# First stage of a fused Conformer/attention trunk: two weight tiles run side by side, and GpSimd adds four of the squares

### What does this kernel compute?

```python
def _rmsnorm(x, g):
    xf = x.astype(jnp.float32)
    y = xf * lax.rsqrt(jnp.mean(xf * xf, axis=-1, keepdims=True) + EPS)
    return (y * g.astype(jnp.float32)).astype(x.dtype)

def _conv_module(h, hist, w_pw1, b_pw1, w_dw, b_dw, ln_g, ln_b, w_pw2, b_pw2):
    a = h @ w_pw1 + b_pw1
    glu = a[..., :D_MODEL] * jax.nn.sigmoid(a[..., D_MODEL:])
    ...
    full = jnp.concatenate([hist, glu], axis=1)
    c = jax.nn.silu(_layernorm(_causal_dwconv(full, w_dw, b_dw), ln_g, ln_b))
    return c @ w_pw2 + b_pw2, full[:, -(CONV_WIDTH - 1):]

for i in range(DEPTH):
    h = _rmsnorm(x, norm_mix[i])
    ...
```

### What was edited?

- The transfer of tile 1's weights goes out after the second of four pieces of X rather than after the fourth; unit 1 comes in two halves, each with its own semaphore, the parameters of the convolution between them.
- TensorE: rows 0 to 3 of tile 0 as before; then rows 0 to 3 of tile 1; then both tiles together for rows 4 to 7. The low products come in halves of four rows.
- Squares: row 1 by VectorE, all others by ScalarE. Those of rows 0 to 3 are summed by TensorE one by one as before; those of rows 4 to 7 are added by GpSimd (three additions), and TensorE takes their sum with one product, after the low products.
- The table of the root is loaded first of all. ScalarE's conversion of tile 1's weights comes ahead of row 4, that of unit 1's first half ahead of the root, that of its second half behind it.
- VectorE's conversions to bf16 and its weight splits are interleaved likewise; the low part of unit 1's second tile is made in turn 0 of the loop, between GA and the GLU.

```diff
@@ -153,7 +153,8 @@
 Y_PARTS = ((0, 3), (3, 6), (6, KT))
 ROOTS = (0, "layer norm", 1, 2, 3, 4)
 
-SUMS_AT = [0] + [KT + 2 * i for i in range(len(ROOTS))]
+SINGLE_SUMS = KT // 2
+SUMS_AT = [0] + [SINGLE_SUMS + 1 + 2 * i for i in range(len(ROOTS))]
 
 
 def build(nc, a):
@@ -304,15 +305,13 @@
 
         def square_made(n):
 
-            if n < KT:
-                return (s_sqv, s_sq)[n % 2 == 0], n // 2 + 1
-            return s_sq, n - KT // 2 + 1
+            if n == 1:
+                return s_sqv, 1
+            return s_sq, max(n, 1)
 
         def square_used(n):
 
             norm, m = divmod(n, KT)
-            if norm == 0:
-                return s_sum, n + 1
             if norm == 1 and m < KT - 1:
                 return s_sqd, max(m, 1)
             if m == KT - 1:
@@ -417,6 +416,7 @@
         s_raw = [sem(f"raw_weights_loaded{i}") for i in range(RAWS + 1)]
         s_raw_first = sem("first_raw_weights_loaded")
         s_raw_second = sem("rest_of_first_raw_tile_loaded")
+        s_raw_unit1 = sem("first_tile_of_second_raw_unit_loaded")
         s_hi_first = sem("first_weight_hi_ready")
         s_hi = sem("weight_hi_ready")
         s_lo = sem("weight_lo_ready")
@@ -456,6 +456,7 @@
         s_conv = sem("conv_taken")
         s_sumc = sem("conv_added_up")
         s_sqd = sem("square_added_by_dve")
+        s_sq0 = sem("first_norm_square_added")
         s_mean = sem("first_tile_mean_ready")
         s_m0 = sem("first_tile_mean_taken")
         s_d = sem("conv_shifted")
@@ -549,9 +550,11 @@
                 sp.dma_start(X[:, 2 * i:2 * i + 2, :], a["x"][i]).then_inc(s_x[i], 16)
                 if i == 0:
                     sp.dma_start(RAW[:, 0, FIRST * P:half], a["w_second"]).then_inc(s_raw_second, 16)
-            sp.dma_start(RAW[:, 0, half:2 * half], a["w_third"]).then_inc(s_raw[0], 16)
+                if i == 1:
+                    sp.dma_start(RAW[:, 0, half:2 * half], a["w_third"]).then_inc(s_raw[0], 16)
+            sp.dma_start(RAW[:, 1, 0:half], a["w_pw1"][1][:, 0:half]).then_inc(s_raw_unit1, 16)
             sp.dma_start(PAR[:, PB1:PFW], a["conv_par"]).then_inc(s_par, 16)
-            load(1)
+            sp.dma_start(RAW[:, 1, half:2 * half], a["w_pw1"][1][:, half:2 * half]).then_inc(s_raw[1], 16)
             sp.dma_start(MASK[:, 0:HALO], a["mask_halo"]).then_inc(s_mask_halo, 16)
             sp.dma_start(HS[:, :, :], a["hist"]).then_inc(s_hist, 16)
             load_taps(0)
@@ -643,6 +646,8 @@
                 F_(ROOT[:, 0:n], PS[:, b, 0:n], ACT.Sqrt, bias=EPSC).then_inc(s_root, 1)
 
 
+            act.wait_ge(s_eps, 1)
+            table(ACT.Sqrt)
             act.wait_ge(s_raw_first, 16)
             F_(HI[:, 0, 0:FIRST * P], RAW[:, 0, 0:FIRST * P], ACT.Copy).then_inc(s_hi_first, 1)
             act.wait_ge(s_gains, 16)
@@ -650,19 +655,22 @@
                 if m % 2 == 0:
                     act.wait_ge(s_x[m // 2], 16)
                 F_(HH[:, m, :], X[:, m, :], ACT.Copy, scale=gain(0, m)).then_inc(s_hh, 1)
-                if m % 2 == 0:
-                    square(m, X[:, m, :])
                 if m == 1:
+                    square(0, X[:, 0, :])
                     act.wait_ge(s_raw_second, 16)
                     F_(HI[:, 0, FIRST * P:KT * P], RAW[:, 0, FIRST * P:KT * P], ACT.Copy).then_inc(s_hi, 1)
-            act.wait_ge(s_raw[0], 16)
-            lo, hi = pieces(0)[1]
-            F_(HI[:, 0, lo:hi], RAW[:, 0, lo:hi], ACT.Copy).then_inc(s_hi, 1)
-            act.wait_ge(s_eps, 1)
-            table(ACT.Sqrt)
+                if m == 3:
+                    square(2, X[:, 2, :])
+                    square(3, X[:, 3, :])
+                    act.wait_ge(s_raw[0], 16)
+                    F_(HI[:, 0, KT * P:2 * KT * P], RAW[:, 0, KT * P:2 * KT * P], ACT.Copy).then_inc(s_hi, 1)
+            for m in range(SINGLE_SUMS, KT):
+                square(m, X[:, m, :])
+            act.wait_ge(s_raw_unit1, 16)
+            F_(HI[:, 1, 0:KT * P], RAW[:, 1, 0:KT * P], ACT.Copy).then_inc(s_hi, 1)
             root(0, NX)
-            for u in range(1, AHEAD):
-                split_hi(u)
+            act.wait_ge(s_raw[1], 16)
+            F_(HI[:, 1, KT * P:2 * KT * P], RAW[:, 1, KT * P:2 * KT * P], ACT.Copy).then_inc(s_hi, 1)
 
             def phases(m):
                 act.wait_ge(s_glu, m + 1)
@@ -912,16 +920,17 @@
             dve.wait_ge(s_gains, 16)
             for m in range(KT):
                 h_lo(0, m, m, 0)
-                if m % 2 == 1:
-                    v.tensor_tensor(square_at(m, NX), X[:, m, :], X[:, m, :], ALU.mult).then_inc(s_sqv, 1)
-            for m in range(KT):
+                if m == 1:
+                    v.tensor_tensor(square_at(1, NX), X[:, 1, :], X[:, 1, :], ALU.mult).then_inc(s_sqv, 1)
+                if m == 3:
+                    split_lo(0, 0)
+                    for k in range(KT // 2):
+                        h_bf16(k, 0)
+            split_lo(0, 1)
+            for m in range(KT // 2, KT):
                 h_bf16(m, 0)
-            split_lo(0, 0)
-            split_lo(0, 1)
+            split_lo(1, 0)
             token_scale(0, NX, False)
-            for u in range(1, AHEAD):
-                split_lo(u, 0)
-                split_lo(u, 1)
             dve.wait_ge(s_par, 16)
             dve.wait_ge(s_mask_halo, 16)
 
@@ -1009,6 +1018,8 @@
                 v.tensor_tensor(VA[:, m % 2, :], bank(2 * m, NX), RS[:, 0, :], ALU.mult).then_inc(s_ev, 1)
                 dve.wait_ge(s_mm, 2 * m + 2)
                 v.tensor_tensor(GA[:, m % 2, :], bank(2 * m + 1, NX), RS[:, 0, :], ALU.mult).then_inc(s_ev, 1)
+                if m == 0:
+                    split_lo(1, 1)
                 dve.wait_ge(s_ev, 2 * m + 2)
                 dve.wait_ge(s_sig, m + 1)
                 v.scalar_tensor_tensor(GLU[:, m, :], VA[:, m % 2, :], par(PB1 + m), SG[:, m % 2, :], ALU.add, ALU.mult).then_inc(s_glu0, 1)
@@ -1368,6 +1379,14 @@
             g.memset(EPSC, EPS).then_inc(s_eps, 1)
             g.memset(MEAN, 1.0 / D).then_inc(s_meanc, 1)
 
+            for i, m in enumerate(range(SINGLE_SUMS + 1, KT)):
+                pool.wait_ge(*square_made(m - 1))
+                pool.wait_ge(*square_made(m))
+                if i >= 1:
+                    pool.wait_ge(s_sq0, i)
+                total = square_at(SINGLE_SUMS, NX)
+                g.tensor_tensor(total, total, square_at(m, NX), ALU.add).then_inc(s_sq0, 1)
+
             def add_squares(norm, w, first=1, end=KT - 1):
 
                 if first == 1:
@@ -1627,34 +1646,55 @@
 
             def first_tiles():
 
+                def product(i, k, h):
+                    w = slice((i * KT + k) * P, (i * KT + k + 1) * P)
+                    mm(bank(i, NX), HI[:, 0, w], h[:, k, :], start=k == 0 and h is HH, stop=False)
+
+                def sum_square(k):
+                    pe.wait_ge(*square_made(k))
+                    mm(PS[:, 7, 0:NX], MEAN, square_at(k, NX), start=k == 0, stop=False).then_inc(s_sum, 1)
+
+                def small_products(i, first, end):
+                    pe.wait_ge(*lo_ready(0, i))
+                    for k in range(first, end):
+                        pe.wait_ge(s_hb, k + 1)
+                        w = slice((i * KT + k) * P, (i * KT + k + 1) * P)
+                        last = mm(bank(i, NX), LO[:, 0, w], HB[:, k, :], start=False, stop=k == KT - 1)
+                    if end == KT:
+                        last.then_inc(s_mm, 1)
+
+                half = KT // 2
                 pe.wait_ge(s_hi_first, 1)
                 for k in range(KT):
-                    w = slice(k * P, (k + 1) * P)
                     if k == FIRST:
                         pe.wait_ge(s_hi, 1)
+                    if k == half:
+                        pe.wait_ge(s_hi, 2)
+                        for j in range(half):
+                            product(1, j, HH)
+                            product(1, j, HL)
                     pe.wait_ge(s_hh, k + 1)
-                    mm(bank(0, NX), HI[:, 0, w], HH[:, k, :], start=k == 0, stop=False)
+                    product(0, k, HH)
+                    if k >= half:
+                        product(1, k, HH)
                     if k < 2:
                         warm(1)
                     pe.wait_ge(s_hl, k + 1)
-                    mm(bank(0, NX), HI[:, 0, w], HL[:, k, :], start=False, stop=False)
+                    product(0, k, HL)
+                    if k >= half:
+                        product(1, k, HL)
                     if k == 1:
                         pe.wait_ge(s_meanc, 1)
-                    if k >= 1:
-                        add_square(k - 1, NX)
-                add_square(KT - 1, NX)
-                pe.wait_ge(s_hi, 2)
-                for k in range(KT):
-                    w = slice((KT + k) * P, (KT + k + 1) * P)
-                    mm(bank(1, NX), HI[:, 0, w], HH[:, k, :], start=k == 0, stop=False)
-                    mm(bank(1, NX), HI[:, 0, w], HL[:, k, :], start=False, stop=False)
```

(17 more changed lines are left out.)

### Where does the old version spend its time?

How to read it: one execution, slowest core, us unless ns; L and a number is a source line. 1 busy time by engine, 2 the same in 40 slices (tenths; PEclk the granted TensorE clock), 3 DMA queues, 4 the chain that set the end, 5 groups by cost and what they waited for, 6 DMA issues and landing times.

```text
span 510.9 us, 11477 instructions; the slowest of 8 cores (506.4 to 510.9 us)
## 1 busy us (share of the span) xinstructions
PE 499.5 (98%) x4280; PEld 469.7 (92%) x4280; DVE 385.3 (75%) x793; ACT 320.9 (63%) x705; POOL 139.8 (27%) x238
## 2 busy tenths in 40 slices
PE   8999999999999999999999999999999999999996
PEld 6899999989999999999999999998789999999895
DVE  3989899979978887776674865457867788886894
ACT  5665455555568887676764542512667886777873
POOL 0000000020325564444450110222332455555021
PEclk9999999979999999999999999999999999999998
DMA  8999977930975674555665452285983949999961
GB/s 209 290 297 286 292 230 239 304 119 0 190 161 196 219 246 174 203 203 196 237 240 205 158 189 98 60 256 174 215 232 113 302 153 290 325 336 316 334 240 42
DMA packets 21153, 109.41 MB, mean 214 GB/s; under 512 B 3586, under 2 KB 6658, under 8 KB 10986
## 3 DMA queue, kind: packets, MB, share of 16 engines
q1 hardware_dynamic: 21098, 108.68, 68.2%
HBM read 107.23 MB, written 1.45 MB: 213 GB/s over the span
## 4 chain that ended last, share of the span: by engine, by line
PE 58%; DVE 16%; issue 11%; POOL 6%; DMA 4%; ACT 2%; SPq 1%; DVEq 0%; POOLq 0%; ACTq 0%
PE PS L1476 14%; PE PS L1478 13%; PE PS L1492 13%; DVE ACC L952 5%; DMA RAW<-in_w_pw 4%; PE PS L1504 4%; DVE LO L878 3%; POOL SL L1398 3%; PE PS L1740 3%; PE PS L1826 2%; PE PS L1553 2%; PE PS L1515 2%; POOL T L1409 2%; PE PS L1775 1%; POOL GK L1407 1%
## 5 line engine op out<-in xcount | busy, mean ns | idle before, releaser
L878 DVE TENSOR_TENSOR LO<-RAW,HI 128x1024 bf16<-128x1024 f32 (+1 forms) x115 | 150.6, 1329 | 11.2 <-ACT HI L626 11.0
L626 ACT ACTIVATE HI<-RAW 128x1024 fp32r<-128x1024 f32 (+1 forms) x113 | 125.0, 1127 | 26.1 <-PE PS L1492 12.5
L1476 PE MATMUL PS<-HP,HI 128*128 128x260 f32 (+2 forms) x464 | 122.7, 297 | 0.0
L1478 PE MATMUL PS<-HP,HI 128*128 128x260 f32 (+2 forms) x464 | 117.5, 287 | 0.0
L1476 PEld LDWEIGHTS PS<-HP,HI 128*128 128x128 f32 x464 | 87.5, 189 | 1.1 <-DVE MF L1157 0.3
L1478 PEld LDWEIGHTS PS<-HP,HI 128*128 128x128 f32 x464 | 87.4, 188 | 0.1
L1398 POOL TENSOR_TENSOR SL<-SL,RS 128x260 f32<-128x260 f32 (+1 forms) x44 | 53.2, 1209 | 63.8 <-ACT SL L758 63.8
L1492 PE MATMUL PS<-HB,LO 128*128 128x260 bf16 (+2 forms) x464 | 63.3, 278 | 0.0
L1492 PEld LDWEIGHTS PS<-HB,LO 128*128 128x128 bf16 x464 | 40.5, 97 | 9.2
L1476 PE MATMUL PS<-MIDH,HI 128*128 128x260 f32 x176 | 43.2, 286 | 0.0
L1478 PE MATMUL PS<-MIDL,HI 128*128 128x260 f32 x176 | 42.5, 282 | 0.0
(11 more groups left out here) (232 smaller groups left out, 1015.8 us busy)
## 6 DMA issues: line engine op xcount, KB each, us to landing
RAW<-in_w_in SPq DMA_DIRECT2D x37, 1024.0 KB, 6.6
RAW<-in_w_dn SPq DMA_DIRECT2D x14, 1408.0 KB, 8.9
RAW<-in_w_pw SPq DMA_DIRECT2D x11, 1024.0 KB, 12.9
TAPS<-in_w_taps SPq DMA_DIRECT2D x11, 704.0 KB, 12.3
RAW<-in_w_q SPq DMA_DIRECT2D x4, 1024.0 KB, 7.2
XRAW<-in_w_in SPq DMA_DIRECT2D x4, 1024.0 KB, 6.9
RAW<-in_w_o SPq DMA_DIRECT2D x3, 1024.0 KB, 6.0
XRAW<-in_w_dn SPq DMA_DIRECT2D x2, 1408.0 KB, 13.1
```

The lines of the kernel that those rows point to most:

```text
L626: F_(HI[:, u % PARTS, lo:hi], raw_unit(u)[:, lo:hi], ACT.Copy).then_inc(s_hi, 1)
L878: v.tensor_tensor(LO[:, u % PARTS, lo:hi], raw_unit(u)[:, lo:hi], HI[:, u % PARTS, lo:hi].bitcast(F32), ALU.subtract).then_inc(s_lo, 1)
L1476: mm(out, HI[:, u % PARTS, w], hi[:, k, c:], start=k == 0, stop=False)
L1478: mm(out, HI[:, u % PARTS, w], lo[:, k, c:], start=False, stop=False)
```

### What were the times without the change?

| | |
|---|---|
| time before, median of 3 | 512.45 us (511.62 to 513.22) |
| profiled execution | span 510.9 us on the slowest of 8 cores (506.4 to 510.9 us) |
| PE busy | 499.5 us, 98% |
| DVE busy | 385.3 us, 75% |
| ACT busy | 320.9 us, 63% |
| POOL busy | 139.8 us, 27% |
| DMA | 109.41 MB, mean 214 GB/s |

### What did the forecast say?

Behind the first two tiles, unit 2's weight transfer, then VectorE, was taken to bound the kernel, not TensorE. An earlier start gains 0 to 0.45 us, likeliest 0.2, the later path unchanged: 512.2 us, no change, range 511.0 to 513.4.

### What happened to the run time?

The edit hardly moved the run time (+0.22%).

The changed kernel takes 513.38 us (median of 20 runs) against 512.29 us of the kernel before on the same chips: 0.22% slower, ratio 1.0022 with a 95% interval of 1.0014 to 1.0031. No change was forecast (512.2 us); what came is a small loss, and the time lies at the upper edge of the range.

What follows compares the result with a forecast made beforehand.

Steps and rivals of the forecast that it cites:

- unit 2's landing sets the chain, which stays on VectorE after it: Unit 2's weight transfer, landing 18.62 us after issue at 8.80 us, gates VectorE's split at 28.54 us; VectorE's taps follow.
- an earlier start alone brings nothing: Ahead of unit 2's split VectorE idled only 0.45 us, nearly all that an earlier start can bring; likeliest gain 0.2 us.
- unit 2 lands when it did, as nothing is added ahead of it: No fewer bytes precede unit 2's transfer; VectorE reaches its split at 27.5 to 28.3 us and waits as before.
- The exchange of X and tile 1's weights: At the start, tile 1's 512 KB go ahead of X's last rows (landed at 10.93 us), estimated 1.7 us later.
- the three additions on GpSimd take about 0.9 us each: Adding squares ahead of the root: 0.78 us for 262 columns, so about 0.9 us for 292.
- VA begins at 21.5 to 22.5 us: After squares, additions, mean, root and a 2 us reciprocal in series, VA at about 21.5 to 22.5 us against 22.64.
- the strongest way to a slower kernel: X 1.5 us later still, GpSimd additions 1.2 us each, root chain 1.5 to 2 us past the gate: 514.2 us; slower 0.10.

### Why was the prediction wrong?

**What was measured, and why.** The change made the kernel 0.22% slower (1.0022, 1.0014 to 1.0031; about 1.1 us). The loss is made ahead of 31 us, at VectorE's split of unit 2's weights: it began at 29.25 us in the mean of the cores instead of 28.15, and the last addition of squares of that stage came 1.1 us later as well. The main cause is in the transfers: with unit 1 cut in two pieces, in the new order, the queue moved 0.64 MB between 14.5 and 18 us in the mean of the cores instead of 0.89, and all of unit 2 had landed at 27.85 us instead of 27.04. The changed kernel without GpSimd's additions (TensorE sums all squares) was 0.31% slower than before with the cut (1.0016 to 1.0045) and not slower with unit 1 whole, 0.9995 (0.9986 to 1.0004) and, in a second series, 0.9989. The second cause is GpSimd's first addition, which took 3.6 to 4.0 us on four of the eight cores (the held cores below) and let the root come so late that on two of them VectorE came to the split after its weights. An estimate from the means of the one profile: of the 1.1 us at the split, the later landing makes 0.8 us, and the late arrival on those two cores (1.0 and 1.4 us behind the point at which the landing would have let them start) the other 0.3.

**That unit 2's landing sets the chain, which stays on VectorE after it: right on six of the eight cores of the changed kernel, and on all with TensorE's sums.** With TensorE summing the squares, unit 2's transfer put ahead of two sets of taps let the split begin at 26.2 us in the mean instead of 28.9, and the kernel took 511.53 us instead of 513.78. In the changed kernel VectorE's turns behind the split kept their 10.97 us. It was also right that an earlier start alone brings nothing: with TensorE summing the squares, VA (the value tile taken from its bank) began 2.0 us earlier than before, and ScalarE waited the time away for unit 2 (2.8 to 3.4 us on every core).

**That unit 2 lands when it did, as nothing is added ahead of it: wrong.** This is the step that failed. The prediction let VectorE wait for unit 2 as before, as tile 1's weights and X only swap places and unit 1 is only cut in two. It took the queue as a number of bytes at one rate. The bytes were the same; the rate was not. All of unit 1 was down at 16.9 us before and at 18.2 us after (means of 8 cores), and unit 2 at 27.04 us before and 27.85 after. With unit 1 whole in the new order it was down at 26.3 and 26.8 us with TensorE's sums, and at 26.8 and 27.1 us with GpSimd's additions. The exchange of X and tile 1's weights did about what was expected: X's last rows landed 1.5 us later (12.9 instead of 11.4 us; 1.7 was estimated). The Trainium skill, DMA: Bandwidth & Descriptors, under "Rules for kernel authors", gives 128 partitions and 1 MiB or more per transfer for the most bandwidth. Unit 1's 1024 KB went to 512 KB pieces here, and the 0.64 MB instead of 0.89 agree with its direction. The cut did not show a cost everywhere, however: in the kernel before, with nothing else changed, unit 1 was down 0.7 us later, but unit 2's split stayed at 28.0 us and the time at 1.0004 (0.9992 to 1.0016). What in the new order (tile 1's weights ahead of X's last rows) makes the cut cost was not taken apart.

**That the three additions on GpSimd take about 0.9 us each: wrong for the first.** The second and third took 0.80 to 0.89 us, as worked out. The first took 1.54 or 1.55 us on four cores and 3.59 to 3.97 us on four. The price was the mean of a group of later additions of GpSimd (262 columns, 0.78 us); here VectorE ran splits and casts beside it without a gap. On a held core the addition ended 0.65 us behind the end of VectorE's run, about the 0.67 us that it takes alone, and with one split taken out of that run it was 2.79 us on the only core that was held. It is no cost of first use: an extra addition at 1.33 us took 0.67 us, and the real first one behind it still 3.93 us on one core. The Trainium skill, SBUF — State Buffer, under "SBUF: two separate sides", says that VectorE and GpSimd share one port pair as an exclusive lock, which VectorE takes in a 2-port mode, or with two SBUF inputs against a GpSimd operation that reads SBUF. This trace agrees: the split reads two SBUF tensors, and on the four cores where GpSimd got in between, VectorE's four casts took 2.19 us instead of 0.97 and the next split 1.82 instead of 1.22.

**That VA begins at 21.5 to 22.5 us: right on half of the cores** (21.5 to 21.8 us), wrong on the held ones (23.8 to 24.4 us). On two of these the chain by the root passed the gate: VectorE came to unit 2's split at 30.0 and 30.1 us without any wait. The prediction had named such a chain as the strongest way to a slower kernel, but by 1.2 us for each addition and a still later X, and it put 0.10 on slower.

**What GpSimd's part costs in time** is less sure. With the cut in place, giving its sums to TensorE gained nothing (1.0031 against 1.0022, on another chip). With unit 1 whole it costs about 1 us (512.54 against 511.52 us side by side; 1.0005 to 1.0030). The two costs do not add up (1.0022 for both together); both delays end at the same split, where the later one counts. Not explained: with TensorE's sums and the cut the last addition of squares came only 0.7 us later than before, and the kernel lost 1.6 us. The slowest core sets the time, so a delay on some of the cores can be enough: in the profile of the changed kernel the four held cores had spans of 510.4 to 511.2 us and the others 508.0 to 509.4.

### What carries over to other kernels?

Where a transfer's landing is the gate, look at how the pieces ahead of it will move, not only at their bytes: cutting a large transfer so that its first half can be used earlier may delay all that lies behind it. Here, with TensorE's sums, the cut alone made the difference between 1.0031 and 0.9995. Work given to an idle GpSimd was cheap here only where VectorE left it a gap: price it from a stretch with the same neighbour, and on all cores, since who gets in first differs from core to core. And ask what the freed time runs into: an earlier start of 2 us was worth nothing until the next transfer came earlier too.

### What did the hardware show that was not expected?

- GpSimd's first addition of 292 columns took 1.54 or 1.55 us, or 3.59 to 3.97 us, in the same program, by core, with starts of the two engines that differ by under 0.1 us between a held core (14.84 us, VectorE's split from 14.54) and a free one (14.80 us, split from 14.45).
- It is held over several VectorE instructions in a row (a split, four casts, a split: 14.54 to 17.78 us, with the addition over at 18.43), not over one.
- Between 15 and 18 us, where small transfers with rows of 648 and 992 bytes pass too, unit 1's packets of 4 KB took 0.36 us each in the mean of the changed kernel's cores, nearly as long as the packets of 8 KB before (0.39 us); between 9 and 12.5 us packets of 4 KB took 0.17 us. In the kernel before with the cut alone they took 0.35 us as well, so this does not tell the two orders apart.
- With unit 2's landing out of the way TensorE became the gate within a few turns: VectorE's turns of 10.97 us became 11.24 us, with 0.2 us of waiting for TensorE ahead of GA in each, and of 2.7 us gained at the split 1.5 us were left 79 us later.
- On core 4 of the changed kernel TensorE waited 1.50 us ahead of its product at 10.67 us, for rows of X, and its granted clock stood at 0.50 (1.2 GHz) from 12 to 14 us and at 0.78 from 14 to 16 us; on the seven others it stayed at 1.00 (2.4 GHz). Its root came no later than that of the other held cores (21.87 us against 21.30 to 21.90).
